# A hybrid decoder layer on eight cores: three ScalarE steps queued one unit later, gated slots moved beside K and V, and the modulation computed by one-column products

### Which function is being tuned?

```python
mod = silu(c) @ w_ada + b_ada            # w_ada (1024, 6144)
shift_a, scale_a, gate_a, shift_f, scale_f, gate_f = split(mod, 6)
h = x * (1.0 + scale_a) + shift_a
proj = h @ w_in                          # q, k, v | g_q, g_k, g_v, g_lr, g_r
# group A: stick-breaking attention, 8 heads of 64, strictly causal
log_beta = log_sigmoid(z); log_one_minus = where(causal, log_sigmoid(-z), 0)
tail = cumsum(log_one_minus, reverse=True) - log_one_minus
o_sb = rms_norm(where(causal, exp(log_beta + tail), 0) @ v)
# group B: gated linear attention, 4 heads, key 64, value 128, chunks of 64
o_gla = gla_chunked(g_q, g_k, g_v, log_sigmoid(g_lr @ w_gate + b_gate) / 16)
o_gla = o_gla * rsqrt(mean(o_gla * o_gla) + RMS_EPS) * gla_norm_g
o_gla = o_gla * silu(g_r)
x = layer_norm(ALPHA * x + (1 + gate_a) * (concat(o_sb, o_gla) @ w_out))
h = x * (1.0 + scale_f) + shift_f
x = layer_norm(ALPHA * x + (1 + gate_f) * conv_glu_ffn(h))   # d_ff 2816
```

### What was edited?

It has three parts. First, the steps in `LATER` (rstd of the layer norm `dR` and `fR`, rstd of the gated norm `g13`, the last product of the gated norm `g14`, and the swish of r, `sr`, `srm`, `hsr`, `hsrm`) are held back while the attention units run, and enter the list one unit later, `g14` two units later; a held step is let go at once when `g8`, `dN`, `fN`, `eM` or the new marker `sw0` comes. Second, the gated slots of tile 0 are spread otherwise: eight of them beside the K and V projections of tile 1 (before: none), and two of them, not one, beside each of its later projections. Third, the first 2048 columns of the modulation are no longer summed by VectorE: TensorE makes 128 products of a 128x128 float32 block of `w_ada` with one column of silu(c), all into one bank, and the eight slices have eight buffers, four of which are those of the first x tiles. So the loads of the x tiles wait for the products of the slice whose buffer they take, and the first load of the V weights waits for four of the eight slices.

```diff
--- before.py
+++ after.py
@@ -90,8 +90,9 @@
     if _x[0] in ("wo", "wd"):
         WOB_IX[_q] = len(WOB_IX)
 NSTG = 2
-BESIDE_KV, BESIDE_Q, AT_R = {1: 0, 2: 8, 3: 10}, {1: 1, 2: 2}, {1: 4, 2: 8, 3: 8}
+BESIDE_KV, BESIDE_Q, AT_R = {1: 8, 2: 8, 3: 10}, {1: 2, 2: 2}, {1: 4, 2: 8, 3: 8}
 MG_LATER = 3
+LATER = {"dR": 1, "fR": 1, "g13": 1, "g14": 2, "sr": 1, "srm": 1, "hsr": 1, "hsrm": 1}
 HALO_ALONE = 9
 NXT = 9
 NXT_OWN = 2
@@ -355,6 +356,7 @@
     assert qi == NPREP and not late
     stream.append([("sw1",)])
     stream += slots
+    stream.append([("sw0",)])
     stream.append([("sw",)])
     stream += [[("dL", 0, i)] for i in range(8)]
     stream.append([("mdx",)])
@@ -455,8 +457,16 @@
     after_unit.update({("fm", t, "Q0", 0): U_FIRST[t - 1] for t in (2, 3)})
     i = 0
     n = 0
+    held = []
+
+    def flush(upto):
+        while held and held[0][0] <= upto:
+            _, s = held.pop(0)
+            pl.add(s, step_weight(s), step_jobs(s))
+
     while n <= NU + 3:
         pl.it(n)
+        flush(n)
         rate = RATE_0 if n < U_FIRST[1] else RATE if n < U_FIRST[3] - 20 else RATE_FFN
         acc += rate
         while i < len(stream):
@@ -473,7 +483,14 @@
                     pl.add(s, step_weight(s), step_jobs(s), [6])
                 elif ("pos",) in g and s[0] != "pos":
                     pl.add(s, step_weight(s), step_jobs(s), [7])
+                elif s[0] in LATER:
+                    held.append((n + LATER[s[0]], s))
+                    held.sort(key=lambda x: x[0])
                 elif s[0] != "pos":
+                    if s[0] in ("sw0", "g8", "dN", "fN", "eM"):
+                        flush(10 ** 9)
+                    if s[0] == "sw0":
+                        continue
                     pl.add(s, step_weight(s), step_jobs(s))
             done_w += w
             i += 1
@@ -751,14 +768,13 @@
 
     KTF = KTS[:, :].bitcast(F32)
     VAF = VAS[:, :].bitcast(F32)
-    WAS = [KTF[:, c * 2048:(c + 1) * 2048] for c in range(4)]
+    WAS = [VAF[:, c * 2048:(c + 1) * 2048] for c in range(4)] + [KTF[:, c * 2048:(c + 1) * 2048] for c in range(4)]
     XV = [VAF[:, c * 2048:(c + 1) * 2048].rearrange("p (k n) -> p k n", k=4) for c in range(4)]
     XT += [KTF[:, h * 2048 + 1536:(h + 1) * 2048] for h in range(4)]
     XT += [VAF[:, 6240 + 512 * h:6752 + 512 * h] for h in range(3)]
     XHT = OC.rearrange("p a n -> p (a n)")[:, 0:256].rearrange("p (k n) -> p k n", k=8)
     HTH = VAS[:, 15552:15808].rearrange("p (k n) -> p k n", k=8)
     SRH, OH = LRAB[96:128, 0:512], LRAB[96:98, 512:1024]
-    SACC = [EU, LL, GB, ACC]
     CBS = HTO.rearrange("p k n -> p (k n)").bitcast(F32)[:, 0:NCB]
 
 
@@ -817,7 +833,7 @@
 
     sem_names = (
         [f"full{b}" for b in range(8)] + [f"free{b}" for b in range(8)] +
-        ["ld_c", "ld_cb", "ld_xh", "ld_wga", "ld_wa0", "ld_wa1", "ld_wa2", "ld_wa3", "ld_brow",
+        ["ld_c", "ld_cb", "ld_xh", "ld_wga", "ld_wa0", "ld_wa1", "ld_wa2", "ld_wa3", "ld_wa4", "ld_wa5", "ld_wa6", "ld_wa7", "ld_brow",
          "su_act", "su_dve", "su_pe", "su_pool", "ld_xt0", "ld_xt1", "ld_xt2", "ld_xt3", "ld_xt4", "ld_xt5", "ld_xt6", "ld_xt7", "ld_xt8", "ld_xv0", "ld_xv1", "ld_xv2", "ld_xv3", "cv_d", "cv_p", "cvh",
          "ld_fm0", "ld_fm1", "ld_fm2", "ld_tm", "sr_a", "sr_p", "st_srh",
          "c_z", "c_e", "c_l", "c_n", "c_w", "c_av", "c_m", "fin_d", "fin_a", "st_ona0", "st_ona1", "fdc", "sw",
@@ -877,12 +893,14 @@
             return PB[b]
 
         e.wait_ge(sm["ld_c"], 32)
-        for c in range(4):
-            e.wait_ge(sm["su_dve"], 2 + 28 + c + 1)
-            for k in range(4):
-                i = mm(PB[0][:, 4 * c + k:4 * c + k + 1], SACC[c][:, k * 128:(k + 1) * 128], ONES[:, 0:1], True, True)
-        i.then_inc(sm["su_pe"], 1)
-        e.wait_ge(sm["su_dve"], 36)
+        e.wait_ge(sm["su_dve"], 2)
+        for kc in range(8):
+            e.wait_ge(sm[f"ld_wa{kc}"], 16)
+            for m in range(16):
+                i = e.matmul(PB[0][:, m:m + 1], lhsT=WAS[kc][:, m * 128:(m + 1) * 128], rhs=CACT[:, kc:kc + 1],
+                             start=kc == 0 and m == 0, stop=True, skip_group_check=True)
+            i.then_inc(sm["su_pe"], 1)
+        e.wait_ge(sm["su_dve"], 4)
         e.wait_ge(sm["su_pool"], 7)
         e.wait_ge(sm["ld_wga"], 32)
 
@@ -1322,9 +1340,7 @@
             return e.activation(out=out, in_=in_, func=func, bias=bias, scale=scale)
 
         def load_wa(kc):
-            if kc >= 4:
-                e.wait_ge(sm["su_dve"], 2 + 4 * (kc - 3))
-            e.dma_start(out=WAS[kc % 4], in_=w_ada[kc * 128:(kc + 1) * 128, 0:2048]).then_inc(sm[f"ld_wa{kc % 4}"], 16)
+            e.dma_start(out=WAS[kc], in_=w_ada[kc * 128:(kc + 1) * 128, 0:2048]).then_inc(sm[f"ld_wa{kc}"], 16)
 
         sa = sm["su_act"]
         e.wait_ge(sm["ld_c"], 32)
@@ -1540,19 +1556,10 @@
         e.wait_ge(sm["su_act"], 3)
         vtt(CACT[:], CACT[:], CCOL, ALU.mult).then_inc(su, 1)
         e.wait_ge(su, 2)
-        for kc in range(8):
-            e.wait_ge(sm[f"ld_wa{kc % 4}"], 16 * (kc // 4 + 1))
-            for c in range(4):
-                wa = WAS[kc % 4][:, c * 512:(c + 1) * 512]
-                if kc == 0:
-                    vts(SACC[c], wa, CACT[:, 0:1], None, ALU.mult).then_inc(su, 1)
-                else:
-                    e.wait_ge(su, 2 + 4 * (kc - 1) + c + 1)
-                    vstt(SACC[c], wa, CACT[:, kc:kc + 1], SACC[c], ALU.mult, ALU.add).then_inc(su, 1)
-        e.wait_ge(sm["su_pe"], 1)
+        e.wait_ge(sm["su_pe"], 8)
         vtt(MODP[:, 0:8], PB[0][:, 0:8], BADA[:, 0:8], ALU.add).then_inc(su, 1)
         vstt(MODP[:, 8:16], PB[0][:, 8:16], 1.0, BADA[:, 8:16], ALU.add, ALU.add).then_inc(su, 1)
-        e.wait_ge(su, 36)
+        e.wait_ge(su, 4)
 
 
         def iteration(n):
@@ -2089,7 +2096,6 @@
         load_fm(0)
         load_fm(1)
         load_fm(2)
-        load_tm(0)
         e.wait_ge(sm["su_pool"], 2)
         e.memset(LRA[32:33, :], 1.0).then_inc(sm["su_pool"], 1)
         e.wait_ge(sm["su_pool"], 3)
@@ -2097,7 +2103,9 @@
         e.memset(QTHZ[:], 0.0).then_inc(sm["su_pool"], 1)
         e.memset(QDZ[0], 0.0).then_inc(sm["su_pool"], 1)
         e.memset(QDZ[1], 0.0).then_inc(sm["su_pool"], 1)
-        e.wait_ge(sm["su_dve"], 36)
+        e.wait_ge(sm["su_pe"], 4)
+        load_tm(0)
+        e.wait_ge(sm["su_dve"], 4)
 
         def cvt(load):
             load, kc = load // 4, 2 * (load % 4) + 1
@@ -2232,15 +2240,14 @@
         e.dma_start(out=CF[:], in_=cf_d).then_inc(sm["ld_c"], 16)
         e.dma_start(out=CBS, in_=cb_d).then_inc(sm["ld_cb"], 16)
         for kc in (0, 2, 4, 6):
-            if kc >= 4:
-                e.wait_ge(sm["su_dve"], 2 + 4 * (kc - 3))
-            e.dma_start(out=WAS[kc % 4], in_=w_ada[kc * 128:(kc + 1) * 128, 0:2048]).then_inc(sm[f"ld_wa{kc % 4}"], 16)
+            e.dma_start(out=WAS[kc], in_=w_ada[kc * 128:(kc + 1) * 128, 0:2048]).then_inc(sm[f"ld_wa{kc}"], 16)
         e.wait_ge(sm["su_pool"], 2)
         e.dma_start(out=WGA[0:16, :], in_=gwg).then_inc(sm["ld_wga"], 16)
         e.dma_start(out=WGA[32:33, :], in_=gbg).then_inc(sm["ld_wga"], 16)
         e.dma_start(out=XHT, in_=xht_d).then_inc(sm["ld_xh"], 16)
         for g in range(4):
             src = xt_d[g // 2, 4 * (g % 2):4 * (g % 2) + 4].rearrange("k p n -> p k n")
+            e.wait_ge(sm["su_pe"], g + 1)
             e.dma_start(out=XV[g], in_=src).then_inc(ring("ld_xv", g), 16)
 
         def load_tile(i):
@@ -2248,7 +2255,7 @@
 
         for i in range(16, 18):
             load_tile(i)
-        e.wait_ge(sm["su_dve"], 34)
+        e.wait_ge(sm["su_pe"], 8)
         for i in range(18, 22):
             load_tile(i)
         e.dma_start(out=BROW, in_=brow_d[:, 0:1024]).then_inc(sm["ld_brow"], 16)
```

### What did one profiled run look like?

How to read it: one execution, slowest core, us unless ns; L and a number is a source line. 1 busy time by engine, 2 the same in 40 slices (tenths; PEclk the granted TensorE clock), 3 DMA queues, 4 the chain that set the end, 5 groups by cost and what they waited for, 6 DMA issues and landing times.

```text
span 2113.8 us, 34157 instructions; the slowest of 8 cores (2095.1 to 2113.8 us)
## 1 busy us (share of the span) xinstructions
PE 1535.9 (73%) x9470; PEld 737.6 (35%) x9640; DVE 1165.2 (55%) x2271; ACT 1082.7 (51%) x1557; POOL 506.2 (24%) x431
## 2 busy tenths in 40 slices
PE   1784765778668676866566677778787877897896
PEld 1342333334333333433233333333333333443442
DVE  4453345655445455433433667753766536874785
ACT  0243243557446554545368766775687853340250
POOL 1234330021023221311000024411123211442362
PEclk9997886788789798877869989999999999999898
DMA  9555631344325233520130066647222363732441
GB/s 265 155 115 142 157 62 56 93 125 103 77 55 145 61 79 80 133 55 13 33 123 11 5 141 126 125 118 236 90 76 76 93 201 122 233 116 89 122 118 40
DMA packets 127098, 225.44 MB, mean 107 GB/s; under 512 B 25203, under 2 KB 40868, under 8 KB 124358
## 3 DMA queue, kind: packets, MB, share of 16 engines
q1 hardware_dynamic: 107062, 181.96, 27.7%
q0 software_dynamic: 19280, 37.10, 11.8%
q10 hardware_dynamic: 576, 4.19, 0.6%
HBM read 228.15 MB, written 32.15 MB: 123 GB/s over the span
## 4 chain that ended last, share of the span: by engine, by line
PE 44%; DVE 23%; issue 14%; ACT 9%; DMA 5%; POOL 1%; DVEq 1%; SPq 1%; POOLq 0%; ACTq 0%
PE PP L867 32%; PE PP L871 8%; DVE ARENA L1523 5%; DVE ARENA L1520 5%; DVE ARENA L1517 4%; DVE OACC L1520 3%; PE PP L942 3%; ACT WT L1322 3%; ACT ES L1322 3%; ACT ARENA L1322 2%; DMA ARENA<-wd_s 2%; ACT SP L1322 2%; DVE ARENA L1526 1%; DMA KT<-w_ada 1%; DVE DST L1809 1%
## 5 line engine op out<-in xcount | busy, mean ns | idle before, releaser
L867 PE MATMUL PP<-ARENA 128*128 128x512 bf16 (+6 forms) x3915 | 889.4, 376 | 162.1 <-DVE ARENA L1526 34.5
L867 PEld LDWEIGHTS PP<-ARENA 128*128 128x128 bf16 (+2 forms) x4000 | 380.0, 103 | 636.9 <-issue 321.1
L2069 POOL TENSOR_TENSOR ARENA<-ARENA 128x512 f32<-128x512 f32 (+3 forms) x229 | 341.9, 1501 | 848.9 <-ACT ARENA L1322 388.5
L1322 ACT ACTIVATE ES<-PP 128x1024 f32<-128x1024 f32 (+3 forms) x320 | 285.4, 892 | 317.1 <-PE PP L871 216.4
L1322 ACT ACTIVATE ARENA<-ARENA 128x512 f32<-128x512 f32 (+2 forms) x347 | 218.5, 630 | 249.1 <-DVE ARENA L1520 131.0
L1322 ACT ACTIVATE WT<-PP 128x1024 bf16<-128x1024 f32 (+3 forms) x320 | 285.8, 893 | 54.5 <-PE PP L871 53.2
L1322 ACT ACTIVATE SP<-ES 128x1024 bf16<-128x1024 f32 (+3 forms) x320 | 296.9, 928 | 0.3 <-issue 0.2
L867 PE MATMUL PP<-QT,KT 64*128 64x512 bf16 (+3 forms) x640 | 130.9, 387 | 210.2 <-ACT WT L1322 207.7
L871 PE MATMUL PP<-SP,CBF 128*128 128x512 bf16 (+3 forms) x883 | 253.4, 397 | 17.3 <-ACT SP L1322 11.1
L1526 DVE COPY ARENA<-PP 128x512 f32<-128x512 f32 (+6 forms) x137 | 78.0, 570 | 195.1 <-PE PP L867 183.1
L942 PE MATMUL PP<-VA,WT 128*128 128x65 bf16 x2176 | 133.0, 205 | 36.4 <-DVE OACC L1520 32.7
(11 more groups left out here) (116 smaller groups left out, 1281.5 us busy)
## 6 DMA issues: line engine op xcount, KB each, us to landing
ARENA<-wd_s SPq DMA_DIRECT2D x88, 256.0 KB, 4.1
ARENA<-wg_s SPq DMA_DIRECT2D x66, 256.0 KB, 2.7
ARENA<-wu_s SPq DMA_DIRECT2D x66, 256.0 KB, 2.7
ARENA<-w_ada SPq DMA_DIRECT2D x64, 256.0 KB, 3.0
ARENA<-wfm POOLq DMA_DIRECT2D x48, 256.0 KB, 4.4
ARENA<-wtm POOLq DMA_DIRECT2D x12, 1024.0 KB, 9.3
ARENA<-w_down SPq DMA_DIRECT2D x44, 256.0 KB, 3.2
KT<-xt SPq DMA_DIRECT2D x32, 256.0 KB, 4.9
```

What stands on the lines that cost most here:

```text
L867: return e.matmul(out, lhsT=lhsT, rhs=rhs, start=start, stop=stop)
L1322: return e.activation(out=out, in_=in_, func=func, bias=bias, scale=scale)
L2069: return e.tensor_tensor(out=out, in0=in0, in1=in1, op=op)
```

### How fast was the old version?

| | before |
|---|---|
| median of 3 runs | 2125.61 us |
| lowest, highest | 2121.58, 2164.38 us |
| profiled execution, its own time | 2115.44 us |
| its span on the slowest core | 2113.8 us |
| spans of all cores | 2095.1 to 2113.8 us |
| TensorE busy | 1535.9 us (73%) |
| TensorE weight loads (overlap) | 737.6 us (35%) |
| VectorE busy | 1165.2 us (55%) |
| ScalarE busy | 1082.7 us (51%) |
| GpSimd busy | 506.2 us (24%) |

### What happened to the run time?

Change in run time: -4.9%.

The change takes 2019.7 us (median of 4 runs, 2014.1 to 2023.39) against 2144.99 us of before (median of 4, 2121.58 to 2244.26), with a ratio of the two times of 0.9509, 95% interval 0.9466 to 0.9551. The median of before is raised by disturbed runs, which all ratios leave out; before takes 2120 us without them, of which the ratio makes 104 us. The profiled execution spans 2016.6 us on its slowest core (before 2113.8).

The account below looks back on a forecast made before the run. It took the unit-by-unit exchange of TensorE and ScalarE, whose queue is in order, to bound the attention. 68 and 22 make 90 us, less a tenth 80; with the start's 5, together 85: 2041 us, range 1990 to 2092.

Parts of the forecast that it names:

- The main cause: Attention, 110 to 1350 us: steps not ready in ScalarE's in-order queue hold the next unit's exponentials; gain 80 us.
- the moved gated slots: Gated slots of tile 0, spread otherwise: counted as nothing.
- the sign of the new modulation at the start: Start of the kernel: 10 us come free, late loads take back 5, so a gain of 5 us.
- waits that come up behind: Attention: a tenth taken off the 90 us for new waits, leaving 80.
- the gated norm 68 us: Attention: of ScalarE's 117.6 us idle for the sum g13 needs, 55 to 60 per cent comes back, about 68.
- the swish of r 22: Attention: of ScalarE's 90.5 us idle for copies, mostly R's rows ahead of sr, a quarter comes back, about 22.
- the three passes over each row: Attention, waits for copies: these passes stay and some waits are others, so only a quarter of 90.5 us counts.
- the last slice's landing (41.0 us) plus 16 products of 0.218 us each: Start: 16 products behind the last w_ada slice take 3.5 us, so 10 of 13.5 us come free.
- the later loads of the x tiles and of V's weights: Start: these load behind w_ada where DMA is already full, which takes back 5 us.

### Why the time came out near the forecast, though two of its steps were wrong

The forecast was 85 us less; 104 were measured. The main cause of the gain is the ScalarE steps put one or two units later: by themselves they take 86 us off 2120. This mechanism was forecast, but the forecast left out a gain of 40 us by the moved gated slots and had the sign of the new modulation at the start wrong, which costs 22 us in this sum (86 + 40 - 22 = 104; made alone it costs 11). That these two errors have opposite signs is luck, and the time is near the forecast in part by it.

**The main cause, which was forecast.** The attention is cut into 320 units of work, and in them ScalarE's queue is in order: a step whose input is not ready keeps the next unit's exponentials waiting, and with them TensorE. Before, ScalarE sat idle 117.6 us for the sum of the gated norm and 90.5 us for copies (mostly those of R's rows, which the swish takes), and TensorE waited 178.5 us for WT, ScalarE's last exponential of a unit. With the held-back steps alone, slots and modulation untouched, the time is 0.9593 of before (0.9566 to 0.9620): 86 us of 2120. The forecast was 80. ScalarE's two waits fell to 63.9 and 50.8 us and TensorE's to 108.0, and no stretch outside the units moved (82.4 to 82.2 us ahead, 339.1 to 338.8 behind). The same amount of ScalarE work is done (1082.7 and 1083.2 us busy in the kernel before and in the whole change); only its place in the queue differs. Two things about the size were not in the forecast. TensorE's three largest waits for VectorE in the attention grew from 70 to 98 us, where the forecast took a tenth, about 10 us, off for waits that come up behind. And TensorE's own work became shorter: on the four cores whose traces have every matmul record in both kernels it is busy for 1533 us, not 1555, at a mean granted clock of 0.892, not 0.878. So some 22 of the 86 us are the same products done faster; they came with the shorter waits, and no run separates the two.

**Its two terms were mis-sized against each other.** The forecast gave the gated norm 68 us and the swish of r 22, less a tenth. With the norm alone held back the kernel gained 40 us (ratio to before 0.9809, 0.9783 to 0.9836), with the swish alone 33 (0.9845, 0.9817 to 0.9873). The norm's wait shrank by 51 us and not by 68, because one unit is often too short: 66.4 of the 117.6 us were still there; and of the 51 us the kernel gained 40. The timeline of ScalarE in the whole change (start, us, work, idle before) shows one such wait still there:

```profile
972.45 0.50 ACT L1340 ACTIVATE GST<-GST 128x4 f32<-128x4 f32 x2 [8.89 <-DVE GST L1533]
```

The swish's term was too small because the forecast let three quarters of its wait stay, for the three passes over each row. The passes do stay, but the wait ahead of them halved (90.5 to 45.1 us). Only a part of the gain came through TensorE's wait for WT, which fell by 10 us (177.8 to 167.4); four of its waits for ScalarE's other work, 11.9 us before, nearly vanished (0.7), which the forecast did not count. In the first 32 units, where no gated norm stands before unit 36, the swish alone gave 15 us, from 191.6 to 176.7. That the sum of the two came out right is partly luck.

**The moved slots were counted as nothing and gave 40 us.** Held-back steps and moved slots together take 0.9403 of before, the held-back steps alone 0.9593. The step that failed was to put the slots at nothing, with no reason given. They fill the early units: the units 0 to 32 have 61.5 of the plan's weights where they had 56.3, and everything behind comes about five units earlier, so that the work left behind the last unit is 299 steps and not 312. That stretch fell from 338.8 to 315.4 us, which is 23 of the 33 us by which the mean of the cores fell. The units took 10 us less (1601.8 to 1591.5), though they have the 13 steps more. When the plan was held so that 312 steps were left again, the stretch behind the last unit took 340.8 us and the ratio was 0.9568: 35 of the 40 us were gone, some 10 of them in the units from 192 on, where the work was made to pause. The account that fits is that a step behind the last unit costs its time, as there is no attention whose gaps could take it, while in the units it goes into waits that exist anyway. How many steps are left behind the last unit can be read from the plan, without a chip.

**The start was forecast to gain 5 us and lost 14.5.** The forecast took the last slice's landing (41.0 us) plus 16 products of 0.218 us each. In the trace modulation is ready at 69, not 54.5, and the new modulation alone made the kernel slower, 1.0052 of before (1.0032 to 1.0072), about 11 us. The 5 us that the forecast gave for the later loads of the x tiles and of V's weights did not show: from modulation to the first unit it is 28 us in both kernels (54.4 to 82.4, and 69.0 to 96.9). Two things failed. First the size of a product. In the kernel before, the group of these products (count, busy us, mean ns of one, idle before) is:

```profile
L867 PE MATMUL PP<-CF,ARENA 128*128 128x1 f32 x32 | 7.0, 352 | 47.3 <-DVE ARENA L1523 47.3
```

And in the kernel after, the two groups by tile (duration in ns: least, median, most; first and last start):

```profile
L900 PE MATMUL PP<-CACT,VA x128: 345/352/353, 14.1 to 41.2; 128*128 128x1 f32 x128
L900 PE MATMUL PP<-CACT,KT x128: 352/352/352, 41.4 to 68.5; 128*128 128x1 f32 x128
```

The program of before makes 4 x 4 = 16 such products, and the row counts 32; after makes 128 and the rows count 256. A float32 product is two records, so one takes 6.97 / 16 = 0.436 us (0.428 after), not 0.218. This was to be seen before: the count of a row has to be held against the loop in the code. The Trainium skill says in "FP8 and Floating Point Precision", section TensorE Precision Notes, that a true float32 product takes four passes through the array; the trace has two records for each and doesn't show what is inside them.

Second, with that size the products can't hide behind the loads. A slice of 16 takes 16 x 0.428 = 6.8 us, eight slices 54.8 us, and TensorE starts at 14.1 us, when the first has landed. From then on the loads do not hold it: the last slices were issued at 9.6 to 10.0 us on ScalarE's queue and landed by about 38 us. The DMA issues of after (KB each, median us to landing) have that pair as:

```profile
KT<-w_ada ACTq DMA_DIRECT2D x2, 1024.0 KB, 27.7
```

From 38 us on, 30 us are products with no slice still to come. With a moving operand of one column a weight load stands against each column: 54.69 us of weight loads in 55 us. They are float32, 333 ns a record (128x128), where the bfloat16 loads of that shape take 103 ns in the mean over the kernel. The Trainium skill says in "TensorE: Matmul & The Clock Gate", section Weight-path perf modes, that the fast weight load is off for float32; the two durations agree with that. No run here tried bfloat16 weights in this place. The clock plays no part: the granted clock is 1.00 from 14 to 69 us, that is the upper level of 2.4 GHz.

VectorE's partial sums of before, 0.747 us each, had been hidden behind the loads except for the last 6 us (41.0 to 47.3), and 16 products of 7 us ended the work. In their place stand the 30 us of products behind the last landing. With the later steps and the moved slots but the modulation of before, the kernel takes 0.9403 of before, against 0.9509 with all three parts: left out, the new modulation would have made the gain 22 us larger.

### What carries over to other kernels?

On an engine with an in-order queue look for short steps with long idle time in front, and place them where their input is ready; count the wait, not the step's own passes, and look again afterwards at how much of it is left. When steps are moved in a plan, count what is left behind the stretch that has gaps to fill: here 13 steps fewer there were 23 us. Before a row's total is divided, hold its count against the loop in the code: a float32 product stands there twice.

### What did the runs show of the hardware that was not expected?

One-column float32 products of a 128x128 block follow each other in 0.428 us at a granted clock of 1.00, as two weight loads of 333 ns and two products of 352 ns that overlap. A slice of 1 MB, which is 16 such blocks, takes TensorE 6.8 us, more than the loads need for each: all eight had landed by about 38 us, when TensorE was at its fourth.
